# A hybrid decoder step: fp16 halves for the state products, an fp16 state update, and bf16 decay rows

### What does this kernel compute?

```python
g = -exp(a_log) * softplus(a + dt_bias);  beta = sigmoid(b)
# prompt: decay between tokens of a chunk
gc = cumsum(g);  decay = exp(where(incl, gc[i] - gc[j], -inf))
# sample: one token per state
v_new = beta * (v - exp(g) * (k @ S))
out   = exp(g) * (q @ S) + (q . k) * v_new
S     = exp(g) * S + outer(k, v_new)
```

### What does the change do?

Decay rows: the running sums of the decay are split into three bf16 parts, transposed once, and laid out so that one bf16 product with 96 rows and 512 columns gives the row of a head, where four fp32 products of 128 columns gave it.

State products: for each of 16 tiles of four states, ScalarE writes the fp16 high half and VectorE the fp16 low half into a ring of two, and TensorE makes two fp16 products for each state instead of one in fp32. The wait for the loaded states moves from TensorE to ScalarE. The spread of the filler steps over the loop changes, and its sum (16) does not. Of the gate work of VectorE, two tiles lie inside the loop and two move behind it.

State update: keys and new values are doubled over 128 partitions and split into fp16 halves; GpSimd expands the fp16 values; two fp16 products take the place of the one in fp32.

```diff
--- before.py
+++ after.py
@@ -205,9 +205,14 @@
         gate_d = nc.dram_tensor("gates", (2, KT, P, T), F32).ap()
 
         nrm_g = [idf[:, 512 * i:512 * i + 512] for i in range(4)] + [R2[:, 512 * i:512 * i + 512] for i in range(4)]
-        vexp = [R2[0:64, 512 * i:512 * i + 512].rearrange("p (r n) -> p r n", r=4) for i in range(2)]
-        kns = gv[0:64, 8:12, :].rearrange("p a b -> p (a b)")[:, 0:P]
-        kqs = gv[:, 1:5, :].rearrange("p a b -> p (a b)")[:, 0:P].rearrange("p (e t) -> p e t", t=2)
+        vexp = [R2[:, 256 * i:256 * i + 256].bitcast(F16).rearrange("p (r n) -> p r n", r=4) for i in range(2)]
+        k16 = gv[:, 8:12, :].rearrange("p a b -> p (a b)")[:, 0:P].bitcast(F16).rearrange("p (s n) -> p s n", s=2)
+        v16 = gsm[:, 0, :].bitcast(F16)
+        pick = gsm[:, 1, :]
+        kv_dup = qm[:, 0:256]
+        kq16 = gv[:, 1:5, :].rearrange("p a b -> p (a b)")[:, 0:P].bitcast(F16).rearrange("p (e s t) -> p e s t", s=2, t=2)
+        S16 = [x.bitcast(F16).rearrange("p (s n) -> p s n", s=2) for x in (vnf[:, 0:512], qm[:, 256:768])]
+        kq_lo, kq_sum = (qm[:, x:x + P].rearrange("p (e t) -> p e t", t=2) for x in (768, 896))
 
         m1 = idf[:, 2 * T:3 * T]
         m2b = qm[:, 0:T]
@@ -217,6 +222,15 @@
         xfs = hTf[:, 0:D]
         postb = hTf[:, D:2 * D]
         osq = hTf[:, 2 * D:2 * D + 10 * P].rearrange("p (r n) -> p r n", r=10)
+        gsf = gsm[:, :, :].rearrange("p a b -> p (a b)")
+        cum_rows = gsf[0:96, 0:256].bitcast(BF16).rearrange("p (c n) -> p c n", c=4)
+        cum3 = gsf[:, 256:352]
+        c16 = gsf[:, 352:400].bitcast(BF16)
+        r32 = gsf[:, 400:432]
+        of_head = gsf[0:96, 432:436].bitcast(BF16)
+        of_chunk = gsf[0:96, 436:440]
+        of_both = gsf[0:96, 440:452]
+        of_head32 = gsf[0:96, 452:460]
         ssq16 = gsm[:, :, :].rearrange("p a b -> p (a b)")[:, 0:80].rearrange("p (t n) -> p t n", t=5)
 
 
@@ -521,14 +535,14 @@
 
             pool.wait_ge(g_oT, BH)
             load_S(BH - 1)
-            pool.wait_ge(s_tsb, 2)
+            pool.wait_ge(s_tsb, 4)
 
             def expand(i, first):
                 for j in range(4):
                     if not (first and j < 2):
                         pool.wait_ge(s_op, 4 * i + (j - 1))
-                    g.tensor_tensor(vexp[j % 2], gsm[0:64, 0:2, :].rearrange("p a b -> p (a b)").unsqueeze(1).broadcast_to([64, 4, P]),
-                                    ident[0:64, bass.ds(16 * i + 4 * j, 4)].unsqueeze(2).broadcast_to([64, 4, P]), ALU.mult).then_inc(s_vx, 1)
+                    g.tensor_tensor(vexp[j % 2], v16.unsqueeze(1).broadcast_to([P, 4, P]),
+                                    pick[:, bass.ds(16 * i + 4 * j, 4)].unsqueeze(2).broadcast_to([P, 4, P]), ALU.mult).then_inc(s_vx, 1)
             expand(0, True)
             with pool.Fori(1, 4) as i:
                 expand(i, False)
@@ -866,15 +880,17 @@
             pe.wait_ge(s_sq, 1)
             pe.wait_ge(nq_rt, nq_ln(10))
             te.matmul(sums_ps[4][:, 0:P], ones[:, :], nrm_s, start=True, stop=True).then_inc(s_nps, 1)
-            zb_part(32)
+            zb_part(16)
+            pe.wait_ge(dec_v, 3)
+            pe.wait_ge(nq_rt, nq_ln(15))
+            te.transpose(sums_ps[2][0:96, 0:P], cum3, ident[:, :]).then_inc(dec_ps, 1)
+            zb_part(16)
             pe.wait_ge(nq_done, 16)
-            pe.wait_ge(dec_v, 2)
+            pe.wait_ge(dec_v, 4)
 
             for h in range(BH):
-                for c in range(TT):
-                    m = te.matmul(mb[2][:, c * P:c * P + P], gv[:, 0, c * BH + h:c * BH + h + 1].broadcast_to([P, P]),
-                                  tri_le[:, :], start=True, stop=True)
-                m.then_inc(g_row, 1)
+                te.matmul(mb[2][:, :], of_head[:, h:h + 1].broadcast_to([96, P]), cum_rows.rearrange("p c n -> p (c n)"),
+                          start=True, stop=True).then_inc(g_row, 1)
                 for c in range(TT):
                     te.transpose(mb[0][:, c * P:c * P + P], UB[:, U_BK + h, tok(c)], ident[:, :])
                     te.transpose(mb[1][:, c * P:c * P + P], UB[:, U_BV + h, tok(c)], ident[:, :])
@@ -961,19 +977,22 @@
                     pe.wait_ge(nq_rt, 32 + h - 3)
                 te.matmul(sums_ps[h % 4], ones[:, :], nrm_g[h], start=True, stop=True).then_inc(nq_ps, 1)
                 zb_part(1)
-            pe.wait_ge(S_in, 16 * 16)
             for q in range(16):
+                pe.wait_ge(kp_lo, 32 + q + 1)
                 for r in range(4):
                     e = 4 * q + r
-                    m = te.matmul(mb[1][:, 2 * e:2 * e + 2], UB[:, U_BK + q, r * P:r * P + P], kqs[:, e, :], start=True, stop=True)
+                    te.matmul(mb[1][:, 4 * e:4 * e + 4], S16[q % 2][:, 0, r * P:r * P + P],
+                              kq16[:, e, :, :].rearrange("p s t -> p (s t)"), start=True, stop=False)
+                    m = te.matmul(mb[1][:, 4 * e:4 * e + 2], S16[q % 2][:, 1, r * P:r * P + P], kq16[:, e, 0, :],
+                                  start=False, stop=True)
                 m.then_inc(s_ks, 1)
-                zb_part(0 if q < 2 or q >= 14 else 2 if q < 6 else 1)
+                zb_part(1)
             zb_part(8)
             pe.wait_ge(s_sq, 2)
             te.matmul(mb[0][:, 192:256], ones[:, :], gsm[:, 4, :], start=True, stop=True).then_inc(s_nps, 1)
             pe.wait_ge(nq_rt, 40)
-            te.transpose(mb[2][0:64, 0:P], gsm[:, 5, :], ident[:, :])
-            te.transpose(mb[2][0:64, P:2 * P], gsm[:, 6, :], ident[:, :]).then_inc(s_tps, 1)
+            te.transpose(mb[2][:, 0:P], kv_dup[:, 0:P], ident[:, :])
+            te.transpose(mb[2][:, P:2 * P], kv_dup[:, P:2 * P], ident[:, :]).then_inc(s_tps, 1)
             zb_part(8)
             zb_part(16)
 
@@ -981,7 +1000,9 @@
                 pe.wait_ge(s_vx, 4 * i + (j + 1))
                 if not (first and j < 2):
                     pe.wait_ge(s_new, 4 * i + (j - 1))
-                te.matmul(mb[2 + j % 2][:, :], kns, vexp[j % 2].rearrange("p r n -> p (r n)"), start=True, stop=True).then_inc(s_op, 1)
+                vx = vexp[j % 2].rearrange("p r n -> p (r n)")
+                te.matmul(mb[2 + j % 2][:, :], k16[:, 0, :], vx, start=True, stop=False)
+                te.matmul(mb[2 + j % 2][:, :], k16[0:64, 1, :], vx[0:64, :], start=False, stop=True).then_inc(s_op, 1)
 
 
             pe.wait_ge(w_lo, G_E + 1)
@@ -1392,8 +1413,13 @@
             for h in range(BH):
                 sc.activation(nrm_g[h], nrm_g[h], ACT.Exp, scale=-0.5).then_inc(nq_rt, 1)
             act.wait_ge(proj_evac, G_Z + 1)
-            for c in range(8, 13):
-                silu_z(c)
+            act.wait_ge(S_in, 16 * 16)
+            for q in range(16):
+                if q >= 2:
+                    act.wait_ge(s_ks, q - 1)
+                sc.activation(S16[q % 2][:, 0, :], UB[:, U_BK + q, 0:NP], ACT.Copy, scale=X_SC).then_inc(kp_sb, 1)
+                if q in (1, 2, 8, 10, 12):
+                    silu_z(8 + (1, 2, 8, 10, 12).index(q))
             zb_out(5)
             act.wait_ge(s_vn, 1)
             sc.activation(gsm[:, 4, :], gsm[:, 3, :], ACT.Square).then_inc(s_sq, 1)
@@ -1401,8 +1427,8 @@
             link(sc.activation(gsm[:, 4, :], mb[0][:, 192:256], ACT.Ln, bias=eps_c, scale=1.0 / HD))
             sc.activation(gsm[:, 4, :], gsm[:, 4, :], ACT.Exp, scale=-0.5).then_inc(s_nrt, 1)
             act.wait_ge(s_tps, 1)
-            sc.activation(kns, mb[2][0:64, 0:P], ACT.Copy).then_inc(s_tsb, 1)
-            sc.activation(gsm[0:64, 0:2, :].rearrange("p a b -> p (a b)"), mb[2][0:64, P:2 * P], ACT.Copy).then_inc(s_tsb, 1)
+            sc.activation(k16[:, 0, :], mb[2][:, 0:P], ACT.Copy).then_inc(s_tsb, 1)
+            sc.activation(v16, mb[2][:, P:2 * P], ACT.Copy).then_inc(s_tsb, 1)
             zb_out(6)
             act.wait_ge(proj_evac, G_Z + 3)
             silu_z(13)
@@ -1910,6 +1936,16 @@
             lo(0, G_D + 3)
             for n in range(8):
                 norm_mul(n)
+            link(ve.tensor_copy(c16[:, 0:32], cum[:, 0:32]))
+            link(ve.tensor_tensor(r32, cum[:, 0:32], c16[:, 0:32], ALU.subtract))
+            link(ve.tensor_copy(c16[:, 32:64], r32))
+            link(ve.tensor_tensor(r32, r32, c16[:, 32:64], ALU.subtract))
+            link(ve.tensor_copy(c16[:, 64:96], r32))
+            ve.tensor_copy(cum3, c16).then_inc(dec_v, 1)
+            link(ve.tensor_reduce(of_head32, ident[0:96, 0:96].rearrange("p (m h) -> p h m", h=BH), AX, ALU.add))
+            link(ve.tensor_copy(of_head, of_head32))
+            link(ve.tensor_reduce(of_both, ident[0:96, 0:96].rearrange("p (m h) -> p m h", h=BH), AX, ALU.add))
+            link(ve.tensor_reduce(of_chunk, of_both.rearrange("p (v c) -> p c v", c=TT), AX, ALU.add))
             lo(1, G_D + 4)
             for n in range(8, 16):
                 norm_mul(n)
@@ -1920,6 +1956,9 @@
```

(49 more changed lines are left out.)

### Where does the old version spend its time?

How to read it: one execution, slowest core, us unless ns; L and a number is a source line. 1 busy time by engine, 2 the same in 40 slices (tenths; PEclk the granted TensorE clock), 3 DMA queues, 4 the chain that set the end, 5 groups by cost and what they waited for, 6 DMA issues and landing times.

```text
span 1862.2 us, 37116 instructions
## 1 busy us (share of the span) xinstructions
PE 1780.5 (96%) x15536; PEld 1498.8 (80%) x15536; DVE 907.6 (49%) x1719; ACT 589.8 (32%) x962; POOL 239.5 (13%) x306
## 2 busy tenths in 40 slices
PE   5999998999999999999988999999999999999997
PEld 4878885888888888877675888888887877788886
DVE  6221227445678878845313444444444355552224
ACT  5212225333223222334337222222225322222333
POOL 4574001720000000020220000000000000000000
PEclk9999999999999999999989999999998999999999
DMA  8254331543343333232331222222223255554334
GB/s 247 82 137 135 90 102 43 140 112 89 94 108 90 90 104 98 69 103 57 87 97 49 52 70 70 70 70 70 70 70 87 75 148 155 150 154 118 99 101 184
DMA packets 291168, 188.01 MB, mean 101 GB/s; under 512 B 12399, under 2 KB 276848, under 8 KB 289202
## 3 DMA queue, kind: packets, MB, share of 16 engines
q1 hardware_dynamic: 267190, 154.77, 30.3%
q0 software_dynamic: 7168, 16.80, 3.1%
q10 hardware_dynamic: 16692, 14.75, 2.4%
HBM read 167.44 MB, written 19.03 MB: 100 GB/s over the span
## 4 chain that ended last, share of the span: by engine, by line
PE 85%; DVE 7%; ACT 4%; issue 2%; DMA 1%; ACTq 0%; POOL 0%; DVEq 0%; SPq 0%
PE pj L590 65%; PE mb L909 3%; PE mb L899 2%; ACT wsp L1119 2%; DVE wsp L1508 2%; DVE idx L1615 2%; PE pj L569 1%; PE mb L918 1%; PE mb L984 1%; PE pj L1047 1%; PE pj L788 1%; PE mb L968 1%; PE mb L679 1%; DMA UA<-in_x_prompt_dram 1%; PE mb L778 1%
## 5 line engine op out<-in xcount | busy, mean ns | idle before, releaser
L590 PE MATMUL pj<-hT,wsp 128*128 128x260 f16 x8640 | 1041.2, 276 | 12.0 <-ACT UA L1144 3.5
L590 PEld LDWEIGHTS pj<-hT,wsp 128*128 128x128 f16 x8640 | 842.3, 98 | 163.9 <-issue 34.3
L1508 DVE SCALAR_TENSOR_TENSOR wsp<-raw,wsp 128x2048 f16<-128x2048 f32 x120 | 274.5, 2288 | 243.5 <-ACT wsp L1119 231.4
L1119 ACT ACTIVATE wsp<-raw 128x2048 f16<-128x2048 f32 x121 | 230.3, 1903 | 138.4 <-PE pj L590 129.0
L590 PE MATMUL pj<-UB,wsp 128*128 128x260 f16 x2112 | 240.9, 273 | 0.0
L590 PEld LDWEIGHTS pj<-UB,wsp 128*128 128x128 f16 x2112 | 203.3, 97 | 43.3 <-issue 12.1
L469 POOL DMA_INDIRECT UB<-in_cache_kidx_dram,off_i x128 | 146.2, 1142 | 230.9 <-PE mb L679 154.4
L590 PE MATMUL pj<-UA,wsp 128*128 128x260 f16 x768 | 88.4, 273 | 0.7 <-issue 0.7
L590 PEld LDWEIGHTS pj<-UA,wsp 128*128 128x128 f16 x768 | 74.3, 97 | 12.4 <-issue 1.0
L1144 ACT ACTIVATE UA<-pj 128x520 f32 (+1 forms) x28 | 16.9, 603 | 204.6 <-PE pj L590 197.1
L2091 DVE TENSOR_TENSOR UA<-mb,hT 128x512 f32<-128x512 f32 (+1 forms) x18 | 11.4, 631 | 114.9 <-ACT hT L1441 108.1
(11 more groups left out here) (462 smaller groups left out, 1844.4 us busy)
## 6 DMA issues: line engine op xcount, KB each, us to landing
raw<-in_w_in_dram SPq DMA_DIRECT2D x92, 1024.0 KB
raw<-in_w_o_dram SPq DMA_DIRECT2D x16, 1024.0 KB
raw<-in_w_pa_dram SPq DMA_DIRECT2D x16, 512.0 KB
raw<-in_w_pb_dram SPq DMA_DIRECT2D x16, 512.0 KB
gates<-kIT ACTq DMA_DIRECT2D x16, 260.0 KB, 2.0
idx<-gates SPq DMA_DIRECT2D x16, 260.0 KB, 2.9
UA<-in_x_prompt_dram SPq DMA_DIRECT2D x4, 1024.0 KB, 12.4
UB<-in_state_ssm_dram POOLq DMA_DIRECT2D x16, 256.0 KB, 5.8
```

What stands on the lines that cost most here:

```text
L590: m = te.matmul(pj[pair][:, half, 0:HALF], wsp[:, slot, ws, k0 + k, :], rhs[:, k, xs, half * HALF:half * HALF + HALF], start=(k == 0 and w ...
L1119: sc.activation(wsp[:, slot, 0, :, :].rearrange("p k n -> p (k n)"), raw[:, slot, :, :].rearrange("p k n -> p (k n)"), ACT.Copy, scale=W_S ...
L1508: ve.scalar_tensor_tensor(out=wsp[:, slot, 1, :, :].rearrange("p k n -> p (k n)"), in0=raw[:, slot, :, :].rearrange("p k n -> p (k n)"), s ...
```

### How fast was the old version?

| | before |
|---|---|
| median of 3 runs | 1859.76 us (1855.14 to 1861.73) |
| profiled execution, its own time | 1863.97 us |
| span of its trace | 1862.2 us |
| TensorE (PE) busy | 1780.5 us, 96% |
| TensorE weight loads (PEld, beside PE) | 1498.8 us, 80% |
| VectorE (DVE) busy | 907.6 us, 49% |
| ScalarE (ACT) busy | 589.8 us, 32% |
| GpSimd (POOL) busy | 239.5 us, 13% |
| mean granted clock of TensorE | 0.983 of full |
| chain of waits that ended last | PE 85%, DVE 7%, ACT 4% |

### What happened to the run time?

About level: a run takes 0.25% less time than it did.

| | before | after |
|---|---|---|
| median of 20 runs | 1858.82 us (1853.34 to 1864.49) | 1854.55 us (1851.17 to 1858.75) |
| span of the profiled execution | 1862.2 us | 1854.2 us |
| TensorE (PE) busy | 1780.5 us, 96% | 1751.6 us, 94% |
| VectorE (DVE) busy | 907.6 us, 49% | 923.8 us, 50% |

The ratio is 0.9975, with a 95% interval from 0.9963 to 0.9987: 4.6 us less (0.0025 x 1858.8), between 2.4 and 6.9. The two traces differ by 8.0 us, more than the runs do; the experiments show why.

A forecast was written before the change was run, and what follows sets the result against it. TensorE, busy 96% of the span, was taken to set the pace. Decay rows 0, state products +4.5 us (between 0 and +9) and state update -9 us gave -4.5 us: 1855.3 us, range 1848 to 1863.

The forecast's parts named there:

- Decay rows: Chunk heads: one bf16 product instead of four fp32 ones only lengthens TensorE's idle time before the transposes; 0 us.
- State update: Merge, where TensorE never rests: two fp16 products of about 0.45 us replace one fp32 of 1.05 us; -9 us over sixteen.
- State products, idle stretch: Before the first state product: TensorE idles some 12.8 us, as the split stands behind the norm multiplications in VectorE's order.
- State products, the new loop: 16 steps: 16 us at full rate, 18 with gate work between the splits, 4 to 5 more if the clock restarts at half.
- State products, the old loop: State products before the change: TensorE reaches them at 1423.4, starts at once, and the loop ends at 1454.0.
- Strongest way to the other side: State products: the idle stretch leaves TensorE at half clock through the whole new loop, +13 us there, ending at about 1864 us.

### Why was the prediction right in sum, and where its steps missed?

The change took 4.6 us off (ratio 0.9975, from 0.9963 to 0.9987), and the forecast was 4.5 us. The main cause is the fp16 state update in the merge, where TensorE never rests: alone it took 9.5 us off (ratio 0.9949, from 0.9930 to 0.9968). The split of the states gave part of it back: alone it cost 6.7 us (ratio 1.0036, from 1.0018 to 1.0053). The two together make 2.8 us off, which agrees with 4.6 within these intervals. That the total came within 0.1 us of the forecast is luck: the terms of the sum were off by more, in both directions.

- Decay rows, forecast to bring nothing: right. With the rows alone changed the ratio was 1.0000 (0.9975 to 1.0025). A head kept its period of 46.07 us, since what ends last at its start are the halves of the next gate weights on ScalarE and VectorE and the masks behind them, not the rows; TensorE's wait for VectorE's masks grew from 0.21 to 0.88 us, and the time saved went there.
- State update, forecast at 9 us less: right. A merge tile fell from 11.89 to 11.37 us, 8.3 us over 16 tiles. The hold per tile, a tile less the 10.84 us of its projection matmuls, fell from 1.05 to 0.53 us, where the forecast had 0.45. (The forecast then took 0.55 us a tile as saved, where its own 1.05 less 0.45 make 0.60; the tile gave 0.52.) The Trainium skill, page "FP8 and Floating Point Precision", section "TensorE Precision Notes", states that a true fp32 product takes four passes through the array; four passes against two, if each of the two fp16 products is one, would halve the hold, and the trace agrees (1.05 to 0.53 us).
- State products, idle stretch forecast at 12.8 us: right, 12.66 us in the changed kernel and with the split alone. VectorE's first low half came at 1434.92, straight behind the norm multiplications.
- State products, the new loop forecast at 18 us and 4 to 5 more for the clock: the clock's term was too large. The loop took 20.2 us. Only three of the 16 steps went at half clock, 1.5 us instead of 0.87, which is 1.9 us; the rest is 18.3. The eight short products of a step, put at about 0.3 us without a row that shows it, took 0.20 to 0.26 us.
- State products, the old loop taken as 30.6 us: this step failed. That was its length in one execution, not its usual one. The same instructions took 23.9 us in a profiled execution of the kernel with the update alone, with the granted clock at 1.00, and 42.2 us in one of the kernel with the rows alone, at 0.54. With a new stage of 33.1 us (12.9 and 20.2) and a cost of 6.7 us, the old loop's usual time is estimated at about 26.4 us (23 to 30 by the interval of that cost), if the split cost time nowhere else. So the split cost 6.7 us, not the 4.5 forecast. The pair of traces flatters it: there the stage grew by 2.6 us (30.5 to 33.1), and by only about 1 us with the 48 matmuls behind it, which took 7.18 us before, partly at half clock, and 5.53 after.
- Strongest way to the other side, an idle stretch that leaves half clock through the whole new loop: it did not come in the changed kernel, where the filler steps were at full rate again from the fourth step on. With 15 filler steps moved ahead of the loop half clock did come (granted clock 0.54 over the loop), behind a filled stretch and in a loop with TensorE busy for 7.25 of 20 us.

Where did the gain of the shorter products go? TensorE's part shrank: with only two of the 16 tiles split, early, and read by all 16 steps, the loop went at 0.87 us a step with no wait for a split, and the launch was 15.6 us shorter than the changed kernel (9.5 to 21.9). So the path of the splits costs about 16 us. It is not simply TensorE's idle stretch: with the filler moved into that stretch the loop still lasted 19.2 us with TensorE busy for 7.25 of 20, and nothing was gained (ratio to the kernel before 0.9993, from 0.9973 to 1.0013). What ends last there is the chain norms, high half on ScalarE, low half on VectorE, product, in a ring of two; it starts at about 1435 and sets the pace. VectorE's two gate tiles stand in that chain: TensorE's two longest waits in the loop, 2.02 us each, come right behind them. No run moved them out of it with all 16 splits kept. How much of the 16 us is due to the late start of the chain and how much to its pace was not taken apart.

The clock explains why one trace of the old loop misled. TensorE showed no idle time in any of the three executions, yet the granted clock was 1.00 in one and fell to 0.50, 1.2 GHz, in two, for some 13 us in the one and to the end of the loop in the other, though all three had run the same 24 records of fp32 products with two columns and the same filler just before. Why it fell in two and not in the third, no run here shows. The runs fit a loop whose length varies, though they do not show the loop itself: of 29 runs of the kernel before, the nine shortest (1851.7 to 1855.1 us) had a mean granted clock of 0.987 to 0.989 over the launch, the nine longest (1861.8 to 1865.1 us) one of 0.978 to 0.983. The Trainium skill, page "TensorE: Matmul & The Clock Gate", section "What's actually happening", says that the number of matmuls at the low clock at a kernel's start varies from run to run of the same kernel; the traces agree, and show it for a stage in the middle of one.

### What carries over to other kernels?

Before pricing a replaced stage from one trace, look at its granted clock: a stage at a mixed clock (0.78 in the old loop here) can be one draw of several, and its length in that trace is no base for a difference. When work moves from TensorE to a split on other engines, find where the split stands in their order; TensorE's saving is worth nothing until that chain starts early enough and keeps pace. In this kernel a shorter product in a stretch where TensorE never waits was worth its full 0.52 us a tile; one whose successor waits for VectorE was worth nothing.

### What was not expected of the hardware?

A TensorE that the trace shows as busy all the time (42.20 of 42.20 us) can stand at half clock for all but about the first 4 us of a stage (granted clock 0.54 over it), and another execution of the same instructions can stay at full clock (1.00 over 23.90 us). In the old loop 8 records of fp32 products with two columns held TensorE for 0.80 us at full clock and 1.56 at half (1425.43 to 1426.23 with the state update alone, and 1424.63 to 1426.19 with the decay rows alone), while 8 fp16 products of two and four columns took 0.26 us at half and 0.20 at full (1437.14 to 1437.40, and 1441.10 to 1441.30, in the changed kernel).
